# Cache loads issued two steps ahead with a fourth buffer, and the out-projection's steps in another order

## The chip, the cores and the metric

The kernel runs on the 8 cores of one Trainium2 chip, each with the same program and its own data. The metric is the device time in microseconds of the slowest core. TensorE multiplies matrices and transposes, VectorE and ScalarE do elementwise work, GpSimd adds and issues the transfers that convert f32 to bf16 on the way, and SyncE issues the others. Each engine works off its own instructions in the order in which the program emits them, and waits on semaphores for the others.

## The reference

One decoder layer for a prompt (4 sequences of 4096) and for 128 samples of 8 tokens with KV caches. Cut to what matters:

```
z = x @ w_in                                   # conv B | conv C | conv h | q,k,v of three groups | gates
yc = gb * causal_depthwise_conv3(gc * hc)      # 512 wide
# attention: three head groups, (window, dilation) = (128,1), (512,4), (2048,16);
# samples attend to their caches (128, 512, 2048 rows of k and v) and to their own 8 tokens
ya = sum_g softmax_g(lse_g) * out_g
mixed = sig(ga) * (yc @ w_conv_out) + sig(gb) * (ya @ w_attn_out)
x1 = layer_norm(ALPHA * x + mixed @ w_o, ln1_g, ln1_b)
x2 = layer_norm(ALPHA * x1 + square(relu(x1 @ w_up)) @ w_down, ln2_g, ln2_b)
```

The new caches are returned too: copies of the old ones moved by 8 rows, with the new rows behind.

## The kernel before

A core has 2048 prompt tokens and 16 samples (128 tokens), together T = 2176 tokens, 17 tiles of 128. They are worked in five blocks, four of 512 tokens and one of 128. The stages follow one another: transposed input, attention of the prompt, conv with the samples' attention woven in, mixing with the gates, out-projection with the first layer norm, and the FFN with the second.

**Conv and samples.** The outer loop has four chunks i of 128 conv channels; at the head of each, `load(w, wcv[i])` puts its weights in one of two slots by GpSimd's queue (768 KB as bf16). The inner loop has the five blocks; each has three groups of 8 matmuls (proj_fm, L409; a group has 128 columns in the fifth block) and a chain on ScalarE and VectorE that ends with L851. Behind each block `sample_step()` does, for its number s from 0 to 17: sample_A(s), sample_B(s-1) and sample_C(s-2). A step is thus a conv block and the sample work behind it. sample_A issues the three transfers of a sample's cache to a slot KV[n % 3] on GpSimd's queue, transposes 26 blocks of keys (L716) through PSUM banks that the conv groups use too, and copies them out (L722, L724). sample_B has the scores (L736), the exponential and the masks. sample_C has the product with the values (L755) from the same slot; for each fourth sample it also reduces the four and transposes the result (L765). A transfer into a slot waits until the sample_C that last read it is done. SyncE issues a copy of about 1 MB of old cache for every sixth call of proj_fm (copy_some).

**Out-projection.** Its loop runs over k from 0 to NT + 1 (NT = 17), with b_s3(k-2), b_s2(k-1), b_s1(k) in that order. b_s1 has 16 matmuls (L964), VectorE's sum with the input (L966) and ln_stats (L929 to L934, with the square root on ScalarE at L932). b_s2 has ln_apply: the activation on ScalarE (L938), the multiplication on VectorE (L940), the addition on GpSimd (L941). b_s3 casts to bf16 on ScalarE (L976), transposes 8 blocks (L979) and copies them out (L981). The input tiles xm come in by SyncE, three slots.

Every operation is recorded by one Tracker; its `_wait` puts a wait in front of an instruction for every buffer that it reads or writes, so the order of the emitting code is the order on each engine. Transfers are recorded at L135.

## Time and profile before

| | us |
|---|---|
| the two runs | 1944.96 and 2075.41, median 2010.18 |
| the profiled execution | 1943.29 |
| its span on the slowest core (core 7) | 1942.3 |
| spans of the eight cores | 1908.4 to 1942.3 |
| TensorE busy with matmuls | 1323.4 (68%) |
| VectorE busy | 759.6 (39%) |
| ScalarE busy | 497.2 (26%) |
| GpSimd busy | 260.8 (13%) |

The engines' names in the rows are PE (TensorE's matmuls), PEld (its weight loads), DVE (VectorE), ACT (ScalarE), POOL (GpSimd), SP (SyncE). Busy time of TensorE counts matmuls with modelled ends. "out<-in" gives a row's tensors; arena is the one on-chip buffer from which all tiles are cut, ps the PSUM banks, c the caches. In brackets stands how long the engine was idle before the row and what ended that.

### The profile page before, as it was taken

The numbers are of one execution on the slowest core, as the hardware profiler recorded it, in microseconds if no ns is written. First come the engines' busy times: TensorE is split into PE (matmuls) and PEld (weight loads), VectorE is DVE, ScalarE is ACT, GpSimd is POOL, SyncE is SP. The second block draws the span as 40 slices with busy tenths as digits, with TensorE's granted clock in tenths as the row PEclk, the third lists the DMA queues.
The fourth block names the chain that finished last, engine by engine and source line by source line (L and its number), as shares of the span: only waits on it lengthen the run. The fifth ranks groups of instructions, "written<-read, shape, count | busy, mean of one in ns | idle before, by whom it ended". The sixth has DMA issues, their size and how long they took to land.

```text
span 1942.3 us, 25314 instructions; the slowest of 8 cores (1908.4 to 1942.3 us)
## 1 busy us (share of the span) xinstructions
PE 1323.4 (68%) x8184; PEld 693.2 (36%) x8184; DVE 759.6 (39%) x1325; ACT 497.2 (26%) x1065; POOL 260.8 (13%) x238
## 2 busy tenths in 40 slices
PE   2429768676671646464679964554499999999851
PEld 2315424434430333343334431222244444444320
DVE  0103324343243313222224432443166555666676
ACT  1201352432446312221123321333111221111222
POOL 2213405013001011111000000222000000000133
PEclk9989858658655878777789986887699999999876
DMA  8985302533224876868355535221943454542222
GB/s 143 114 94 100 49 16 58 93 99 124 96 96 65 143 124 116 120 119 131 79 83 109 76 105 133 87 108 54 194 109 82 92 126 113 130 84 69 76 87 87
DMA packets 123716, 193.58 MB, mean 100 GB/s; under 512 B 58754, under 2 KB 106370, under 8 KB 121540
## 3 DMA queue, kind: packets, MB, share of 16 engines
q0 software_dynamic: 106880, 73.78, 29.2%
q1 hardware_dynamic: 16708, 118.19, 18.6%
q8 instruction: 69, 1.13, 0.3%
q14 instruction: 59, 0.48, 0.1%
HBM read 250.44 MB, written 102.57 MB: 182 GB/s over the span
## 4 chain that ended last, share of the span: by engine, by line
PE 53%; DMA 21%; DVE 9%; issue 7%; ACT 5%; POOL 3%; DVEq 0%; ACTq 0%; POOLq 0%; SPq 0%
PE ps L409 12%; PE ps L1010 11%; PE ps L1024 11%; DMA arena<-c 9%; PE ps L964 4%; PE ps L613 2%; DMA arena<-wqk 2%; PE ps L716 2%; PE ps L582 2%; DMA arena<-xm 2%; DMA arena<-xp 2%; PE ps L531 2%; PE ps L755 2%; ACT arena L596 2%; PE ps L890 1%
## 5 line engine op out<-in xcount | busy, mean ns | idle before, releaser
L409 PE MATMUL ps<-arena 128*128 128x512 bf16 (+1 forms) x1696 | 349.3, 367 | 42.7 <-DMA arena<-wqk 39.0
L1010 PE MATMUL ps<-arena 128*128 128x512 bf16 (+1 forms) x1280 | 242.7, 352 | 32.6 <-DMA arena<-wup 24.0
L1024 PE MATMUL ps<-arena 128*128 128x512 bf16 x1088 | 248.6, 390 | 22.3 <-DVE arena L1030 16.3
L409 PEld LDWEIGHTS ps<-arena 128*128 128x128 bf16 x1696 | 160.9, 104 | 218.2 <-issue 75.0
L1015 ACT ACTIVATE arena<-ps 128x512 f32<-128x512 f32 (+1 forms) x160 | 82.0, 532 | 385.3 <-PE ps L1010 375.0
L1030 DVE TENSOR_TENSOR arena<-ps,arena 128x512 f32<-128x512 f32 x238 | 163.5, 690 | 36.0 <-PE ps L1024 30.0
L1010 PEld LDWEIGHTS ps<-arena 128*128 128x128 bf16 x1280 | 116.6, 99 | 159.5 <-issue 39.9
L1016 DVE TENSOR_TENSOR arena<-arena 128x512 bf16<-128x512 f32 (+1 forms) x160 | 101.3, 648 | 170.0 <-ACT arena L1015 169.1
L1024 PEld LDWEIGHTS ps<-arena 128*128 128x128 bf16 x1088 | 107.3, 100 | 159.9 <-issue 41.7
L716 PE MATMUL ps<-arena 128*128 128x128 bf16 x416 | 45.4, 302 | 122.2 <-DMA arena<-c 115.8
L941 POOL TENSOR_TENSOR arena<-arena 128x1024 f32<-128x1024 f32 x34 | 80.4, 2366 | 325.2 <-DVE arena L940 325.2
L605 DVE TENSOR_TENSOR arena<-arena 128x256 bf16<-128x256 bf16 (+1 forms) x138 | 47.1, 344 | 165.1 <-ACT arena L596 163.7
L613 PE MATMUL ps<-arena 128*64 128x128 bf16 x384 | 67.2, 307 | 64.1 <-DVE arena L605 64.0
L964 PE MATMUL ps<-arena 128*128 128x512 bf16 x272 | 87.9, 495 | 29.8 <-DMA arena<-wo 29.8
L596 ACT ACTIVATE arena<-ps 128x128 bf16<-128x128 f32 (+1 forms) x276 | 86.3, 319 | 83.7 <-PE ps L582 68.1
L582 PE MATMUL ps<-arena 32*128 32x128 bf16 (+1 forms) x552 | 83.1, 390 | 12.4 <-ACT arena L553 12.4
L716 PEld LDWEIGHTS ps<-arena 128*128 128x128 bf16 x416 | 41.3, 142 | 129.1 <-issue 129.1
L397 POOL TENSOR_TENSOR arena<-arena 128x512 bf16<-128x512 f32 (+3 forms) x36 | 40.0, 1112 | 289.8 <-DVE arena L394 288.5
L613 PEld LDWEIGHTS ps<-arena 128*64 128x64 bf16 x384 | 36.5, 149 | 117.2 <-issue 117.1
L376 PE MATMUL ps<-arena 128*128 128x128 bf16 x264 | 33.4, 306 | 60.8 <-DMA arena<-xp 35.3
L722 ACT COPY arena<-ps 128x512 bf16<-128x512 bf16 x64 | 34.1, 532 | 151.8 <-PE ps L716 131.2
L979 PE MATMUL ps<-arena 128*128 128x128 bf16 x136 | 13.2, 255 | 86.2 <-ACT arena L976 86.2
(123 smaller groups left out, 1443.6 us busy)
## 6 DMA issues: line engine op xcount, KB each, us to landing
arena<-c POOLq DMA_DIRECT2D x16, 1024.0 KB, 12.1
kv512s<-c SPq DMA_DIRECT2D x16, 1008.0 KB, 5.7
kv2048s<-c SPq DMA_DIRECT2D x16, 1008.0 KB, 5.8
arena<-xm SPq DMA_DIRECT2D x17, 512.0 KB, 6.6
y<-arena SPq DMA_DIRECT2D x17, 512.0 KB, 2.7
arena<-c POOLq DMA_DIRECT2D x16, 512.0 KB, 7.8
arena<-wup POOLq DMA_DIRECT2D x8, 1024.0 KB, 11.1
arena<-wdn POOLq DMA_DIRECT2D x8, 1024.0 KB, 12.1
```

The lines of the kernel that those rows point to most:

```text
L409: (lambda e, kc=kc: e.matmul(ps[bk][:, 0:n], wslot.ap[:, j, kc, :], xsrc[:, kc, t0:t0 + n], start=(kc == 0), stop=(kc == KC - 1)))
L582: (lambda e, hf=hf: e.matmul(ps[bk][:, 0:ncols], ksrc[32 * h:32 * h + 32, hf, ksl], qT[32 * h:32 * h + 32, hf, qsl], start=(hf == 0), stop ...
L596: tr.op("act", lambda e: e.activation(P[:, hh, 0:ncols], ps[bk][:, 0:ncols], AF.Exp, scale=SCALE), reads=(psb[bk],), writes=(P_b,))
L613: fns.append(lambda e, h=h, hh=hh, first=first: e.matmul(ps[bk][0:64, h * 128:(h + 1) * 128], vsrc[:, h * 64:(h + 1) * 64], P[:, hh, qi * ...
L716: fns.append(lambda e, qi=qi, src=src: e.transpose(pbf[:, qi * 128:(qi + 1) * 128], src, identb))
L941: tr.op("pool", lambda e: e.tensor_tensor(dst, dst, lnt.ap[:, 1, :], ALU.add), reads=tuple(dst_bufs) + (lnt.b,), writes=tuple(dst_bufs))
L964: tr.group("pe", [(lambda e, f=f: e.matmul(ps[bk][:, :], mixT[:, f, tsl], Wo.ap[:, f, cs_], start=(f == 0), stop=(f == 7))) for f in range ...
L1010: tr.group("pe", [(lambda e, kc=kc: e.matmul(ps[bk][:, 0:n], wu.ap[:, kc, fi * 128:(fi + 1) * 128], x1T[:, kc, t0:t0 + n], start=(kc == 0) ...
L1015: tr.op("act", lambda e: e.activation(r_[:, 0:n], ps[bk][:, 0:n], AF.Relu), reads=(psb[bk],), writes=(r_b,))
L1016: tr.op("dve", lambda e: e.tensor_tensor(hidT[:, fi, t0:t0 + n], r_[:, 0:n], r_[:, 0:n], ALU.mult), reads=(r_b,), writes=(hid_b[bi],))
L1024: tr.group("pe", [(lambda e, fi=fi: e.matmul(ps[bk][:, :], hidT[:, fi, tsl], wd.ap[:, fi, cs_], start=(fi == 0), stop=(fi == 3))) for fi i ...
L1030: tr.op("dve", lambda e: e.tensor_tensor(X1[:, tt, cs_], ps[bk][:, :], X1[:, tt, cs_], ALU.add), reads=(X1_b[tt], psb[bk]), writes=(X1_b[t ...
```

## The change

It has two parts.

First, the transfers of a sample's cache leave sample_A and form sample_D. KV has four slots in place of three. sample_D(0) and sample_D(1) are emitted ahead of the conv loop, and sample_step emits sample_D(i+2) behind sample_C(i-2).

Second, the out-projection's work is cut into four: b_tr (transposes and copy out), b_gb (multiplication and addition of the layer norm), b_mm (matmuls, sum, statistics, and now the normalising activation) and b_cast (the cast). The loop has one step more.

```diff
-        KV = [Slot("kvg%d" % i, ar.alloc(BF16, 13, 520)) for i in range(3)]
+        KV = [Slot("kvg%d" % i, ar.alloc(BF16, 13, 520)) for i in range(4)]
...
-        def sample_A(n):
-            kv = KV[n % 3]
-            KTu, KTu_b = KTu2[n % 2], KTu2_b[n % 2]
+        def sample_D(n):
+            kv = KV[n % 4]
             srcs = [caches[0][n].rearrange("(p b) c -> p b c", b=1),
...
                     tr.dma("pool", kv.sem, dstv, srcs[g])
             kv.b.w = {kv.sem: tr.cnt[kv.sem]}
             kv.b.r = {}
+
+        def sample_A(n):
+            kv = KV[n % 4]
+            KTu, KTu_b = KTu2[n % 2], KTu2_b[n % 2]
...
             if 0 <= i - 2 < NSEQ:
                 sample_C(i - 2)
+            if i + 2 < NSEQ:
+                sample_D(i + 2)
+
+        sample_D(0)
+        sample_D(1)
...
-        def b_s1(tt):
+        def b_tr(tt):
...
+        def b_gb(tt):
+            dst, dst_bufs = X1[:, tt, :], (X1_b[tt],)
+            tr.op("dve", lambda e: e.tensor_tensor(dst, dst, lnt.ap[:, 0, :], ALU.mult), reads=dst_bufs + (lnt.b,), writes=dst_bufs)
+            tr.op("pool", lambda e: e.tensor_tensor(dst, dst, lnt.ap[:, 1, :], ALU.add), reads=dst_bufs + (lnt.b,), writes=dst_bufs)
+
+        def b_mm(tt):
...
             ln_stats(pre, (pre_b,), tt)
...
+            tr.op("act", lambda e: e.activation(X1[:, tt, :], pre, AF.Identity, bias=lns[:, 15:16], scale=lns[:, 14:15]),
+                  reads=(pre_b, lns_b), writes=(X1_b[tt],))
+
+        def b_cast(tt):
...
-        for k in range(NT + 2):
-            if 0 <= k - 2 < NT:
-                b_s3(k - 2)
-            if 0 <= k - 1 < NT:
-                b_s2(k - 1)
-            if k < NT:
-                b_s1(k)
+        for j in range(NT + 3):
+            if 0 <= j - 3 < NT:
+                b_tr(j - 3)
+            if 0 <= j - 1 < NT:
+                b_gb(j - 1)
+            if j < NT:
+                b_mm(j)
+            if 0 <= j - 2 < NT:
+                b_cast(j - 2)
```

GpSimd's queue at the start of the conv stage, as a piece of the difference; each three rows with c are one sample's cache (128, 512 and 2048 rows), wcv is a chunk's weights:

```order
 L397 TENSOR_TENSOR arena<-arena 128x128
 L398 TENSOR_TENSOR arena<-arena 128x128
+L135 DMA arena<-c 128x512
+L135 DMA arena<-c 128x4x512
+L135 DMA arena<-c 128x8x512
+L135 DMA arena<-c 128x512
+L135 DMA arena<-c 128x4x512
+L135 DMA arena<-c 128x8x512
 L135 DMA arena<-wcv 128x24x128
 L135 DMA arena<-c 128x512
```

Two samples' caches now stand ahead of the first chunk's weights, which stood first.

GpSimd's queue of the kernel before around the second chunk's weights; s_d_kvg is a slot's semaphore, and s_pe the wait for a sample_C. The first rows are sample 3's load and sample 4's:

```order
L135 DMA arena<-c 128x512 [waits s_d_kvg0,s_pe]
L135 DMA arena<-c 128x4x512
L135 DMA arena<-c 128x8x512
L135 DMA arena<-c 128x512 [waits s_d_kvg1,s_pe]
L135 DMA arena<-c 128x4x512
L135 DMA arena<-c 128x8x512
L135 DMA arena<-wcv 128x24x128
L135 DMA arena<-c 128x512 [waits s_d_kvg2,s_pe]
```

The same place of the changed kernel, with sample 5's and sample 6's loads ahead of the weights:

```order
L135 DMA arena<-c 128x512 [waits s_d_kvg1,s_pe]
L135 DMA arena<-c 128x4x512
L135 DMA arena<-c 128x8x512
L135 DMA arena<-c 128x512 [waits s_d_kvg2,s_pe]
L135 DMA arena<-c 128x4x512
L135 DMA arena<-c 128x8x512
L135 DMA arena<-wcv 128x24x128
L135 DMA arena<-c 128x512 [waits s_d_kvg3,s_pe]
```

The load right ahead of the weights waited for sample_C(1), and waits now for sample_C(2), the last one of the chunk's fifth block.

ScalarE's queue of the kernel before in two tiles of the out-projection: square root (L932), cast (L976), copy out (L981), activation (L938):

```order
L932 ACTIVATE arena<-arena 128x1 [waits s_dve]
L976 CAST arena<-arena 128x1024 [waits s_pool]
L981 COPY arena<-ps 128x8x128 [waits s_pe]
L938 ACTIVATE arena<-arena 128x1024 [waits s_dve]
L932 ACTIVATE arena<-arena 128x1 [waits s_dve]
L976 CAST arena<-arena 128x1024 [waits s_pool,s_act]
L981 COPY arena<-ps 128x8x128 [waits s_pe]
L938 ACTIVATE arena<-arena 128x1024 [waits s_dve]
```

And of the changed kernel: square root (L939), activation (L991), cast (L996), copy out (L967):

```order
L939 ACTIVATE arena<-arena 128x1 [waits s_dve]
L991 ACTIVATE arena<-arena 128x1024 [waits s_dve]
L996 CAST arena<-arena 128x1024 [waits s_pool]
L967 COPY arena<-ps 128x8x128 [waits s_pe]
L939 ACTIVATE arena<-arena 128x1 [waits s_dve]
L991 ACTIVATE arena<-arena 128x1024 [waits s_dve]
L996 CAST arena<-arena 128x1024 [waits s_pool,s_act]
L967 COPY arena<-ps 128x8x128 [waits s_pe]
```

The current tile's activation now stands between its square root and the cast of an earlier tile, for which TensorE's next transposes wait.

## Rows read from the trace of the kernel before

**Rows 1.** The page's costly groups: busy us, mean ns, idle before, releaser

```profile
L716 PE MATMUL ps<-arena 128*128 128x128 bf16 x416 | 45.4, 302 | 122.2 <-DMA arena<-c 115.8
L979 PE MATMUL ps<-arena 128*128 128x128 bf16 x136 | 13.2, 255 | 86.2 <-ACT arena L976 86.2
```

**Rows 2.** Stages: window, us, busy PE, PEld, DVE, ACT, POOL, clock, DMA, GB/s

```profile
612.00:962.00 350.00, 196.52 (x1744) 130.23 (x1744) 89.50 (x184) 86.56 (x204) 40.35 (x52) 0.77 0.73 118
1176.00:1362.00 186.00, 98.36 (x408) 42.20 (x408) 75.57 (x136) 58.79 (x69) 40.06 (x18) 0.78 0.26 90
```

**Rows 3.** Timeline (start us, us, row, idle before), TensorE, a sample's transposes

```profile
803.15 2.93 PE L716 MATMUL ps<-arena 128*128 128x128 bf16 x26 [14.65 <-DMA arena<-c]
```

**Rows 4.** Timeline, GpSimd's issues in the conv stage

```profile
612.75 1.45 POOL L135 DMA_DIRECT2D arena<-wcv  x1 [134.46 <-DVE arena L660]
...
787.61 2.17 POOL L135 DMA_DIRECT2D arena<-c  x3 [17.20 <-PE ps L409]
789.76 1.43 POOL L135 DMA_DIRECT2D arena<-wcv  x1
809.34 2.17 POOL L135 DMA_DIRECT2D arena<-c  x3 [18.14 <-PE ps L755]
```

**Rows 5.** Timeline, TensorE, transposes of a sample whose load had landed

```profile
667.60 1.17 PE L716 MATMUL ps<-arena 128*128 128x128 bf16 x18 [2.71 <-DVE arena L851]
```

**Rows 6.** Transfers: rates of 612:652 and 731:748 in 40 slices; a load's largest

```profile
GB/s 0 0 66 0 71 132 136 121 141 121 105 101 153 162 154 150 147 154 156 157 150 157 159 146 155 168 137 166 171 160 174 133 108 102 115 512 663 0 1 10
...
GB/s 0 0 0 10 89 202 109 137 202 207 200 214 200 195 212 207 210 207 202 214 207 205 210 205 149 15 0 0 0 0 0 0 0 0 0 0 0 0 1388 1079
...
arena<-c POOLq DMA_DIRECT2D x16, 1024.0 KB, 12.1
```

**Rows 7.** Timeline, boundaries of chunks; last row: weights' transfer, us to landing

```profile
626.37 0.35 PE L813 MATMUL ps<-arena 128*128 128x2 bf16 x8 [39.26 <-ACT arena L672]
...
707.42 2.02 PE L755 MATMUL ps<-arena 128*32 128x257 bf16 x16
...
711.13 5.35 PE L409 MATMUL ps<-arena 128*128 128x512 bf16 x24
...
786.99 1.51 PE L409 MATMUL ps<-arena 128*128 128x128 bf16 x24
...
790.37 0.29 DVE L851 TENSOR_TENSOR arena<-ps,arena 128x128 bf16<-128x128 f32 x1
...
806.85 1.93 PE L755 MATMUL ps<-arena 128*32 128x257 bf16 x16
...
813.66 6.91 PE L409 MATMUL ps<-arena 128*128 128x512 bf16 x24
...
arena<-wcv POOLq DMA_DIRECT2D x1, 768.0 KB, 17.5
```

**Rows 8.** Timeline, a steady tile of the out-projection

```profile
1260.43 5.30 PE L964 MATMUL ps<-arena 128*128 128x512 bf16 x16
...
1268.30 0.21 DVE L931 BATCH_NORM_AGGREGATE arena<-arena 128x2 f32<-128x12 f32 x1
1268.60 0.29 ACT L932 ACTIVATE arena<-arena 128x1 f32<-128x1 f32 x1 [5.76 <-DVE arena L931]
1268.80 1.03 ACT L976 CAST arena<-arena 128x1024 bf16<-128x1024 f32 x1
...
1269.27 0.16 DVE L934 SCALAR_TENSOR_TENSOR arena<-arena 128x1 f32<-128x1 f32 x1
...
1270.09 0.61 PE L979 MATMUL ps<-arena 128*128 128x128 bf16 x8 [4.35 <-ACT arena L976]
```

**Rows 9.** Timeline, the out-projection's first tiles and its end

```profile
1187.65 0.16 DVE L934 SCALAR_TENSOR_TENSOR arena<-arena 128x1 f32<-128x1 f32 x1
1188.18 1.24 ACT L938 ACTIVATE arena<-arena 128x1024 f32<-128x1024 f32 x1 [0.90 <-DVE arena L934]
...
1205.02 1.48 DVE L966 SCALAR_TENSOR_TENSOR arena<-arena,ps 128x512 f32<-128x512 f32 x2 [4.75 <-DMA arena<-xm]
...
1361.85 0.91 POOL L135 DMA_DIRECT2D arena<-wup  x1 [3.24 <-PE ps L979]
```

More of the change, by code:

```diff
@@ L657, in build_program @@
         BOFF = (0, 1, 5)
-        KV = [Slot("kvg%d" % i, ar.alloc(BF16, 13, 520)) for i in range(3)]
-        for i in range(3):
+        KV = [Slot("kvg%d" % i, ar.alloc(BF16, 13, 520)) for i in range(4)]
+        for i in range(4):
             tr.op("dve", lambda e, i=i: e.memset(KV[i].ap[:, :, 512:513], 1.0), writes=(KV[i].b,))
@@ L744, in sample_C @@
         def sample_C(n):
-            kv = KV[n % 3]
+            kv = KV[n % 4]
             nl = n % 4
@@ L951, in build_program @@
         NT = T // 128
-        def b_s1(tt):
+        def b_tr(tt):
+            tsl = slice(tt * 128, (tt + 1) * 128)
+            xb_, xbb = x1b[tt % 2], x1b_b[tt % 2]
+            bk = next_bank()
+            pbf = ps[bk][:].bitcast(BF16)
+            tr.group("pe", [(lambda e, kc=kc: e.transpose(pbf[:, kc * 128:(kc + 1) * 128], xb_[:, kc * 128:(kc + 1) * 128], identb))
+                            for kc in range(KC)], reads=(xbb, cb), writes=(psb[bk],))
+            tr.op("act", lambda e: e.copy(x1T[:, :, tsl], pbf.rearrange("p (a b) -> p a b", a=KC)), reads=(psb[bk],), writes=(x1T_b[tt],))
+        def b_gb(tt):
[3 more added lines that the diff above has]
+        def b_mm(tt):
             if tt % 2 == 0:
@@ L968, in b_s1 @@
             ln_stats(pre, (pre_b,), tt)
-        def b_s2(tt):
-            ln_apply(pre3[tt % 3], (pre3_b[tt % 3],), X1[:, tt, :], (X1_b[tt],), tt)
-        def b_s3(tt):
-            tsl = slice(tt * 128, (tt + 1) * 128)
+            lns, lns_b = lns3[tt % 3], lns3_b[tt % 3]
+            tr.op("act", lambda e: e.activation(X1[:, tt, :], pre, AF.Identity, bias=lns[:, 15:16], scale=lns[:, 14:15]),
+                  reads=(pre_b, lns_b), writes=(X1_b[tt],))
+        def b_cast(tt):
             xb_, xbb = x1b[tt % 2], x1b_b[tt % 2]
             tr.op("act", lambda e: e.copy(xb_, X1[:, tt, :]), reads=(X1_b[tt],), writes=(xbb,))
-            bk = next_bank()
-            pbf = ps[bk][:].bitcast(BF16)
-            tr.group("pe", [(lambda e, kc=kc: e.transpose(pbf[:, kc * 128:(kc + 1) * 128], xb_[:, kc * 128:(kc + 1) * 128], identb))
-                            for kc in range(KC)], reads=(xbb, cb), writes=(psb[bk],))
-            tr.op("act", lambda e: e.copy(x1T[:, :, tsl], pbf.rearrange("p (a b) -> p a b", a=KC)), reads=(psb[bk],), writes=(x1T_b[tt],))
-        for k in range(NT + 2):
-            if 0 <= k - 2 < NT:
-                b_s3(k - 2)
-            if 0 <= k - 1 < NT:
-                b_s2(k - 1)
-            if k < NT:
-                b_s1(k)
+        for j in range(NT + 3):
[7 more added lines that the diff above has]
+                b_cast(j - 2)
         tr.pop(); ar.pop()
```

## The prediction

> **What bounds the kernel now.** I began with the page's table of costly groups: TensorE is busy 68% of the span, so the question is where it waits. Two of its groups wait for long, and they are the two places that the change touches: the transposes of the sample caches at L716 stand behind 115.8 us of waiting for cache loads, those of the out-projection at L979 behind 86.2 us of waiting for ScalarE's cast at L976 [rows 1]. The table by stages gives the frames: conv and samples 612 to 962 us, out-projection 1176 to 1362 us, with a mean clock of 0.77 and 0.78 of full speed, so that some of the work in both runs at 1.2 GHz [rows 2].
>
> In the conv stage the timeline shows how a wait comes about. TensorE reaches the transposes of a sample and idles for a load, here for 14.65 us [rows 3]; over the 15 samples that wait, 115.8 us are 7.7 us each [rows 1]. That load was not issued late in the program: GpSimd's queue holds little else, so it issues the load of sample n as soon as sample_C(n-3) frees the slot, 0.56 us after those matmuls end (808.78 to 809.34) [rows 4, 7]. Three slots thus already give one step of lead. When nothing is waited for, the first 8 transposes go at once (8 take 0.61 us, rows 8), then TensorE waits 2.71 us for VectorE's L851, which holds the shared PSUM bank, and 18 more take 1.17 us [rows 5]. After a wait for a load, all 26 run at the lower clock, 2.93 us [rows 3].
>
> In the out-projection the timeline is regular. One tile has 16 matmuls in 5.30 us, a gap of 4.35 us, and 8 transposes in 0.61 us. What ends the gap is the cast of the tile before, and the cast stands in ScalarE's row behind the square root of the current tile (0.29 us from 1268.60, the cast from 1268.80) [rows 8]. The chain in each tile is: matmuls, VectorE's sums and statistics, square root, cast, transposes, next matmuls.
>
> **Part 1, the cache loads.** The fourth slot changes the release from sample_C(n-3) to sample_C(n-4), one step earlier. The largest of a load's three transfers lands 12.1 us after its issue [rows 6], a step without waits takes roughly as long, so two steps of lead should cover nearly every load. The 15 waits of 115.8 us go [rows 1]. In 13 of these steps VectorE's wait of 2.71 us appears in their place (35 us), and the transposes take 0.61 + 1.17 us in place of 2.93 (15 us back) [rows 3, 5]. Net: -115.8 + 35 - 15 = **-96 us**.
>
> But GpSimd issues in order, and the conv weights use the same queue. At the start two cache loads now stand ahead of the first weights. A load is 1.70 MB as written (1024 KB in the largest transfer, 512 and 128 KB in the others, by their shapes), the weights are 768 KB, together 4.2 MB, and the row of rates, in steps of 1 us from 612, sums to that at about 645 us; the first matmul came at 626.37 [rows 6, 7]. With about 1 us to the first matmul, and nothing else for TensorE to do: **+19.5 us**. If the two loads ran at the 207 GB/s of a lone load, 3.4 MB would cost 16.4 us; at 150 GB/s 22.7 us [rows 6].
>
> Later the weights of the next chunk are due exactly when they are issued. Before, five loads stood between the first and second weights, too, but the last was sample 4's, released by sample_C(1) one step before the boundary. Now the last is sample 6's, released by sample_C(2), which is the last work of that step. The trace has the pair: cache load issued 787.61, weights issued 789.76 and landed 17.5 us later, so 19.65 us after the first issue and, with 0.56 us in front, 20.2 us after the releasing matmuls [rows 4, 7]. The boundary itself takes TensorE 1.7 us (709.44 to 711.13), or 4.9 us where a group of four samples closes (808.78 to 813.66) [rows 7]. The second weights: 20.2 - 1.7 = 18.5 us. The third, behind sample 11 and released by sample_C(7), which closes a group: 20.2 - 4.9 = 15.3 us. The fourth stand behind sample 15, released by sample_C(11), a short step early. That gives 3.2 us for the closing group (4.9 - 1.7), 7.7 us for the 128-column step (3.7 us to the end of L851, from 786.99 to 790.66, then 1.17 us of transposes, about 0.9 of scores, as 806.85 - 803.15 - 2.93 leaves and an overlap hides, and 1.93 of sample_C), and 1.7 us for the boundary: 20.2 - 12.6 = 7.6 us. Sum: **+41 us**. After such waits the conv matmuls start at the lower clock; the block at 813.66 took 6.91 us where 5.35 is the full-speed value, 1.6 us [rows 7]. I take 2 us for each of the three: **+6 us**.
>
> Part 1 is then -96 + 19.5 + 41 + 6 = **-29.5 us**. Its bounds: -10 us if loads queue behind each other at 150 GB/s (3.1 us more on each of some six loads, with the copies between them), and -50 us if the weights land 14 us after the release, as the first needed no more than 13.6 us from its issue at 612.75 to the first matmul, with nothing ahead [rows 4, 7]: 6 us less in three places.
>
> A row bears on the rate. A load alone moves 207 GB/s, three at once with all cores starting together about 155 GB/s [rows 6]; these count bytes written as bf16, so 310 GB/s are read. After the change the stage moves 16 loads, four times the weights and eight copies of about 1 MB before the last load, some 39 MB, in about 280 us, 140 GB/s, below the lower rate, and I charge nothing more. The Trainium skill (HBM Reference, Specifications) puts a core's share with both cores of a pair streaming at 358 GB/s. By that, 78 MB read or moved would need 218 us, also less than the stage; a stage bound by transfers is thus unlikely either way.
>
> **Part 2, the out-projection.** The change moves the transposes one step later but also puts the cast behind the normalising activation of the current tile in ScalarE's row. TensorE's transposes still wait for a cast of the step before, and that cast now comes after more work. Worked from the steady tile: the small VectorE operation that activation needs starts 1269.27 and ends 1269.43; the activation takes 1.24 us [rows 9], and ScalarE's next operation begins about 0.1 us before the end of the one before (1268.80 against 1268.89) [rows 8]. Between VectorE's end and ScalarE's start lie 0.1 us (1268.51 to 1268.60, before the square root) to 0.37 us (1187.81 to 1188.18 in the first tile) [rows 9]. The cast then begins 1270.67 to 1270.94 in place of 1268.80: 1.87 to 2.14 us later. I take 1.9 us, as nothing but a semaphore separates them.
>
> How often? The first three tiles now run their matmuls without transposes between them, but VectorE cannot finish tile 2 before its input arrives (1205.02, a wait of 4.75 us for xm) [rows 9]; nothing is gained there. From tile 3 to tile 16 each of 14 tiles starts 1.9 us later than the one before it gained: **+26.6 us**. GpSimd's addition and VectorE's multiplication lie beside the matmuls as before. At the end one cast and one set of transposes (1.03 + 0.61 us) come to lie beside the last addition, against 1.9 us of later activation; between -2 and +2 us, I take **-0.5 us**. The FFN weights are still released by the last transposes (1361.85) [rows 9], so the whole delay goes to the end.
>
> **Sum.** 1943.3 - 29.5 + 26.6 - 0.5 = **1940 us**, against the profiled execution's 1943.3. The two runs shown differ much (1945 and 2075, median 2010); the profiled one agrees with the lower, and I forecast for executions of that kind. Two parts of nearly 30 us each cancel.
>
> **The rivals.**
> *The clock in the out-projection, slower.* The gap grows from 4.35 to about 6.2 us, with 5.3 us of matmuls. At full speed 24 such matmuls take 5.35 us [rows 7], so 16 would take 3.6 us; 5.30 us means that about eight of them ran at 1.2 GHz, while the transposes ran fast [rows 8]. If everything in a tile ran slow, matmuls would take 7.1 us and the transposes 0.9 (26 of them take 2.93 us, rows 3): 2.1 us more, in 14 tiles 29 us, so 1969 us. It decides once it costs over 0.2 us a tile, since the forecast is only 3 us below before. For it: the mean clock of 0.78 shows that gaps of 4.35 us already cost speed [rows 2]. Against it: after a wait of 14.65 us, three times as long, 2.93 us of transposes ran slowly, but sample_C's 16 matmuls 3.7 us later took 1.93 us, which is full speed [rows 3, 7]. The Trainium skill (TensorE: Matmul & The Clock Gate, What's actually happening) says that half rate is the default and activity lifts it; by that rule longer gaps bring this rival, and the 1969 us would be its time too. Chance 0.15, of which a third, together with a conv gain at its lower bound, passes +2%.
>
> *The out-projection gets its gap back, faster.* If what held the cast were really the addition on GpSimd, a step more of distance would remove the gap of 4.35 us: -61 us in 14 tiles, 1943.3 - 29.5 - 61 = 1853 us. Against it: in the steady tile the cast follows the square root at once, with no wait of its own [rows 8], and the order on ScalarE is explicit. Chance 0.05.
>
> *The weights come in time.* If the boundaries cost nothing, part 1 is -96 + 19.5 = -76.5 us, and the time 1943.3 - 76.5 + 26.1 = 1893 us. The order of the queue speaks against it. Chance 0.06.
>
> *Transfers bind.* If all loads run at the contended rate and the lead does not cover them, part 1 gives nothing or -10 us: 1943.3 - 5 + 26 = 1964 us. For it: nearly every wait now is for a transfer, and the copies share the engines. Chance 0.12.
>
> **How the numbers follow.** The forecast as worked out, 1915 to 1955 us, has 0.62. Two per cent, 39 us, is about what a measurement of this kernel can tell from no change. The faster cases reach 1904 us only in the second and third rival (0.11) and at the far end of the forecast (0.03): faster 0.14. Slower needs 1982 us: the clock rival with a weak part 1, and some of the transfer rival: 0.10. Within 2%: 0.76. The range must take in the clock and the transfer rivals and stops short of the two fast ones: 1905 to 1972 us.
>
> **What would show it.** In the profile after: waits for cache loads at the transposes nearly gone and two to three waits of 7 to 18 us for the conv weights, at each new chunk; the first conv matmul some 19 us later; in the out-projection a gap of about 6.2 us before each tile's transposes, ended by the cast, and a tile's period of about 12 us in place of 10.1. I am wrong if the gap shrinks, if the slow part of each tile grows, or if cache waits stay.

## The result, and the profile after

The changed kernel takes 1970.2 us (median of 12 runs, 1962 to 2039), the kernel before 1949.9 us on the same chips (11 runs). The ratio is 1.011, with a 95% interval of 1.008 to 1.014: about 21 us slower. The forecast was 3 us faster. The time lies inside the forecast's range, on the other side of no change. Some executions of every kernel, here one of each of the two, were slower at a lower granted clock; the ratios here and below leave those out.

The times of three stages tell most of it. I cut each core's trace at four of GpSimd's issues (the first load of the conv stage, `wco`, `wo`, and the first `wup` after it) and take the mean over the eight cores. The mixing stage between conv and out-projection isn't touched.

| us | conv and samples | mixing | out-projection |
|---|---|---|---|
| before | 346.5 | 185.8 | 209.1 |
| after | 337.2 | 185.4 | 243.4 |
| difference | -9.3 | -0.4 | +34.3 |
| forecast | -29.5 | 0 | +26.1 |

Together +24.6 us in the profiled executions, 21 us in the timed ones. Both parts came out worse than forecast, the first by 20 us, the second by 8.

The page's costly groups of the kernel after, the two that wait in these stages (busy us, mean ns, idle before, releaser):

```profile
L965 PE MATMUL ps<-arena 128*128 128x128 bf16 x136 | 17.2, 306 | 112.4 <-ACT arena L996 93.0
...
L820 PE MATMUL ps<-arena 128*128 128x2 bf16 x32 | 1.4, 165 | 107.8 <-DMA arena<-wcv 107.8
```

L965 is what L979 was [rows 1]: its idle time grew from 86.2 to 112.4 us, and the same 136 transposes are busy for 17.2 us in place of 13.2. The sample transposes (L716 before, L719 now) have left the list. In their place stands L820, the first matmul of each conv chunk, which waits for the weights `wcv`. TensorE's waits in the conv stage (core 0: us in total, times, longest):

```profile
PE ps L820 <- DMA arena<-wcv: 107.8, 4, 60.5
PE ps L719 <- DVE arena L858: 38.4, 15, 3.1
...
PE ps L719 <- DMA arena<-c: 4.7, 1, 4.7
```

and the same core of the kernel before:

```profile
PE ps L716 <- DMA arena<-c: 109.0, 13, 12.9
...
PE ps L716 <- DVE arena L851: 6.4, 3, 2.7
```

So the waits for caches are nearly gone, as forecast, and VectorE's wait of about 2.7 us has come in their place in nearly every step that has a sample. The four waits for weights, one at each chunk (timeline, TensorE, core 0; the first includes the time before the stage):

```profile
653.06 0.35 PE L820 MATMUL ps<-arena 128*128 128x2 bf16 x8 [60.45 <-DMA arena<-wcv]
...
737.99 0.35 PE L820 MATMUL ps<-arena 128*128 128x2 bf16 x8 [20.79 <-DMA arena<-wcv]
...
830.47 0.35 PE L820 MATMUL ps<-arena 128*128 128x2 bf16 x8 [17.10 <-DMA arena<-wcv]
...
907.27 0.35 PE L820 MATMUL ps<-arena 128*128 128x2 bf16 x8 [9.49 <-DMA arena<-wcv]
```

GpSimd's issues show why. At the start six transfers of two caches stand ahead of the weights. At the second chunk sample 6's load waits for TensorE's sample_C(2), and the weights stand behind it (the trace names L862 as releaser, the small transpose that follows sample_C(2) at once). The load before, sample 5's, had been issued only 7.8 us earlier (708.87 to 716.68):

```profile
618.52 4.37 POOL L135 DMA_DIRECT2D arena<-c  x6 [134.14 <-DVE arena L660]
622.87 1.43 POOL L135 DMA_DIRECT2D arena<-wcv  x1
...
708.87 2.17 POOL L135 DMA_DIRECT2D arena<-c  x3 [11.65 <-PE ps L409]
716.68 2.17 POOL L135 DMA_DIRECT2D arena<-c  x3 [5.64 <-PE ps L862]
718.83 1.43 POOL L135 DMA_DIRECT2D arena<-wcv  x1
```

The weights issued at 718.83 let the first matmul run at 737.99, 21.3 us after the load ahead of them was issued.

Steady tiles of the out-projection on core 0, TensorE and then ScalarE:

```profile
1217.74 1.01 PE L965 MATMUL ps<-arena 128*128 128x128 bf16 x8 [6.21 <-ACT arena L996]
1218.55 5.82 PE L985 MATMUL ps<-arena 128*128 128x512 bf16 x16
1230.57 1.01 PE L965 MATMUL ps<-arena 128*128 128x128 bf16 x8 [6.21 <-ACT arena L996]
...
1367.48 1.01 PE L965 MATMUL ps<-arena 128*128 128x128 bf16 x8 [6.36 <-DVE arena L971]
```

```profile
1227.22 0.30 ACT L939 ACTIVATE arena<-arena 128x1 f32<-128x1 f32 x1 [7.37 <-DVE arena L938]
1228.14 1.24 ACT L991 ACTIVATE arena<-arena 128x1024 f32<-128x1024 f32 x1 [0.62 <-DVE arena L941]
1229.29 1.03 ACT L996 CAST arena<-arena 128x1024 bf16<-128x1024 f32 x1
```

In [rows 8] the gap is 4.35 us and the cast stands right behind the square root. Now the activation lies between them, and the cast starts 2.07 us after the square root (1229.29 - 1227.22) in place of 0.20. The gap is 6.21 us. A tile takes 12.48 us ((1367.48 - 1217.74) / 12) in place of 10.1: 2.4 us more, of which the gap is 1.86.

### The profile page after: what moved, and what is told of

Its sections match the earlier page's. It is cut to its first block, busy times and chain, and to the rows that moved or that the text cites. A ratio compares the mean times of both kernels' runs of the same rounds, so it can differ in the third digit from the quotient of the medians.

```text
span 1969.6 us, 25317 instructions; the slowest of 8 cores (1934.4 to 1969.6 us)
## 1 busy us (share of the span) xinstructions
PE 1328.5 (67%) x8184; PEld 687.7 (35%) x8184; DVE 759.3 (39%) x1326; ACT 496.2 (25%) x1065; POOL 261.7 (13%) x238
## 4 chain that ended last, share of the span: by engine, by line
PE 55%; DMA 17%; DVE 10%; issue 8%; ACT 6%; POOL 2%; DVEq 0%; ACTq 0%; POOLq 0%; SPq 0%
PE ps L409 15%; PE ps L1027 11%; PE ps L1041 10%; DMA arena<-wcv 4%; PE ps L985 4%; DMA arena<-wqk 3%; PE ps L613 2%; PE ps L582 2%; DMA arena<-xp 2%; DMA arena<-xm 2%; PE ps L531 2%; PE ps L758 2%; DMA arena<-wo 2%; ACT arena L596 1%; PE ps L897 1%
## 5 line engine op out<-in xcount | busy, mean ns | idle before, releaser
L409 PE MATMUL ps<-arena 128*128 128x512 bf16 (+1 forms) x1696 | 357.9, 373 | 42.5 <-DMA arena<-wqk 40.3
L1027 PE MATMUL ps<-arena 128*128 128x512 bf16 (+1 forms) x1280 | 242.0, 352 | 34.1 <-DMA arena<-wup 25.5
L1041 PE MATMUL ps<-arena 128*128 128x512 bf16 x1088 | 249.4, 392 | 21.7 <-DVE arena L1047 16.5
L409 PEld LDWEIGHTS ps<-arena 128*128 128x128 bf16 x1696 | 163.0, 105 | 224.5 <-issue 85.4
L1027 PEld LDWEIGHTS ps<-arena 128*128 128x128 bf16 x1280 | 116.3, 99 | 160.8 <-issue 40.7
L1041 PEld LDWEIGHTS ps<-arena 128*128 128x128 bf16 x1088 | 107.4, 100 | 160.1 <-issue 41.5
L965 PE MATMUL ps<-arena 128*128 128x128 bf16 x136 | 17.2, 306 | 112.4 <-ACT arena L996 93.0
L582 PE MATMUL ps<-arena 32*128 32x128 bf16 (+1 forms) x552 | 83.3, 391 | 12.1 <-ACT arena L553 12.1
L135 POOL DMA_DIRECT2D arena<-c x48 | 34.7, 729 | 366.1 <-PE ps L758 203.2
L376 PE MATMUL ps<-arena 128*128 128x128 bf16 x264 | 33.4, 306 | 63.3 <-DMA arena<-xp 37.2
L820 PE MATMUL ps<-arena 128*128 128x2 bf16 x32 | 1.4, 165 | 107.8 <-DMA arena<-wcv 107.8
L393 DVE TENSOR_TENSOR arena<-ps,arena 128x512 f32<-128x512 f32 (+1 forms) x36 | 22.1, 614 | 126.3 <-PE ps L409 118.9
L987 DVE SCALAR_TENSOR_TENSOR arena<-arena,ps 128x512 f32<-128x512 f32 x34 | 23.4, 688 | 120.4 <-PE ps L985 115.3
## 6 DMA issues: line engine op xcount, KB each, us to landing
arena<-c POOLq DMA_DIRECT2D x16, 1024.0 KB, 14.6
```

The lines of the kernel that those rows point to most:

```text
L409: (lambda e, kc=kc: e.matmul(ps[bk][:, 0:n], wslot.ap[:, j, kc, :], xsrc[:, kc, t0:t0 + n], start=(kc == 0), stop=(kc == KC - 1)))
L582: (lambda e, hf=hf: e.matmul(ps[bk][:, 0:ncols], ksrc[32 * h:32 * h + 32, hf, ksl], qT[32 * h:32 * h + 32, hf, qsl], start=(hf == 0), stop ...
L1027: tr.group("pe", [(lambda e, kc=kc: e.matmul(ps[bk][:, 0:n], wu.ap[:, kc, fi * 128:(fi + 1) * 128], x1T[:, kc, t0:t0 + n], start=(kc == 0) ...
L1041: tr.group("pe", [(lambda e, fi=fi: e.matmul(ps[bk][:, :], hidT[:, fi, tsl], wd.ap[:, fi, cs_], start=(fi == 0), stop=(fi == 3))) for fi i ...
```

## The experiments

Ratios are against the kernel before on the same chip, with their 95% intervals; us are medians. Stage times are the mean of the eight cores, cut as above, each from one profiled execution. Kernels with the same out-projection (after, e2, e3, e5, e6, e12) gave 237.1 to 243.4 us for it, and those with the same conv stage as the changed kernel (after, e1, e4, e7, e8) 334.0 to 338.7 us, so a difference of a few us between two stages says nothing.

### Each part alone

e1 has the changed samples with the old out-projection, e2 the old samples with the changed out-projection:

```diff
 # e1: b_s1, b_s2, b_s3 and their loop as before; sample_D and KV[4] as changed
 # e2: KV[3] and the load in sample_A as before; b_tr, b_gb, b_mm, b_cast as changed
```

> The first part of the change alone (four slots, loads issued two steps ahead), with the out-projection of before. If the two parts act apart, and the conv stage lost 346.5 - 337.2 = 9.3 us on the mean of eight cores as the two profiles say, this is 9 us faster than before, near 1940 us, ratio 0.995. If the loads' new placing also disturbs later stages, or if the stage's gain was given back elsewhere, it is at 1950 us or above.

> The second part alone (the out-projection in four pieces), with the sample loads of before. If the out-projection is where the time went, this is 32 us slower than before (183.4 us from first matmul to the FFN's first weights became 215.9 us), near 1982 us, ratio 1.016. If the clock in the out-projection depends on what ran ahead of it, or the loss came from the conv stage, it is closer to before, under 1965 us.

e1: 0.993 (0.990 to 0.996), 1937.1 against 1948.8 us; conv stage 337.4, out-projection 209.8. e2: 1.014 (1.009 to 1.019), 1978.3 us; conv stage 349.2, out-projection 241.5. The parts add up: by the ratios -13 and +28 us make +15, the whole change +21, within the intervals. The loads gain, but less than half of what was forecast; the out-projection's part alone is slower than the kernel before.

### Why the loads gain so little: the weights in the same queue

e5 mends the start only, e6 the three later chunks only, e3 both (its edit is shown). The first weights go ahead of the caches, and the next chunk's weights are issued behind a chunk's second block, three steps before they are needed:

```diff
-        sample_D(0)
-        sample_D(1)
...
-            load(w, wcv[i].rearrange("s (kc p) c -> p s kc c", p=128))
+            if i == 0:
+                load(w, wcv[0].rearrange("s (kc p) c -> p s kc c", p=128))
+                sample_D(0)
+                sample_D(1)
...
                 sample_step()
+                if bi == 1 and i + 1 < 4:
+                    load(wcv_s[(i + 1) % 2], wcv[i + 1].rearrange("s (kc p) c -> p s kc c", p=128))
```

> The changed kernel, with the conv weights' transfers in other places of GpSimd's queue: the first chunk's ahead of samples 0 and 1, the next chunk's two steps into the chunk before. If the weights' place is what ate the gain, 21.6 us at the start and about 47 us at three boundaries come back, less the cache waits that then appear, so 45 to 65 us off 1970: 1905 to 1925 us. If the conv stage is bound by transfers and the boundaries only gave the loads time to catch up, the waits for weights turn into waits for caches and the time stays within 15 us of 1970.

> The changed kernel with one half of the weights' edit: the first chunk's weights ahead of samples 0 and 1, the later ones where the change left them. The first conv matmul comes some 21 us earlier (11 us after the first issue in place of 32). If that is time on the path, 15 to 21 us less than the changed kernel, about 1952 us on the scale of 1970. If the loads that now land later take it back as waits at the first samples, under 10 us are left.

> The other half: samples 0 and 1 stay ahead of the first weights, and each later chunk's weights are issued two steps into the chunk before. The three waits at the boundaries, together about 47 us, go. With all edits together 36 us of the conv stage were gained of the 68 us of both waits. If the start is worth its 20 us, this is worth 15 us, about 1955 us; if the start is given back as waits and the boundaries carry the gain, it is worth 30 us or more, 1940 us or below.

| | ratio | us | conv stage | from after | waits for caches, mean of the cores |
|---|---|---|---|---|---|
| after | 1.011 | 1970.2 | 337.2 | | 2.7 |
| e5, start | 1.003 (1.001 to 1.006) | 1950.5 | 324.3 | -12.9 | 11.7 |
| e6, later chunks | 0.989 (0.984 to 0.994) | 1922.2 | 302.5 | -34.7 | 25.1 |
| e3, both | 0.991 (0.987 to 0.994) | 1934.9 | 301.4 | -35.8 | 43.6 |

The later waits for weights were 48.8 us a core (20.79 + 17.10 + 9.49 on core 0), and e6 gets 34.7 of them back. The start came 21.6 us later than before the change; e5 gets 12.9 back. Both together get back 35.8 us, where I had expected 45 to 65, and e3's ratio is no better than e6's. The last column says where the rest went: what TensorE no longer waits for weights, it waits in part for caches that have not landed. Between e6 and e3 the first matmul comes 21 us sooner, and the waits for caches grow by 18.5 us. On core 3 of e3: the waits in the conv stage, one such step, and the stage (window, us, busy PE, PEld, DVE, ACT, POOL, clock, DMA share, GB/s):

```profile
PE ps L719 <- DMA arena<-c: 54.1, 7, 14.5
```

```profile
788.09 2.93 PE L719 MATMUL ps<-arena 128*128 128x128 bf16 x26 [14.54 <-DMA arena<-c]
```

```profile
615.00:925.00 310.00, 193.07 (x1744) 123.36 (x1744) 88.74 (x181) 85.84 (x204) 40.40 (x53) 0.81 0.91 134
```

The wait of 14.54 us is of the kind of [rows 3], with four slots and two steps of lead. The DMA engines are busy 91% of this stage, where before they were busy 73% [rows 2]. So the lead alone no longer decides; how fast the transfers land does.

### Who crowds the loads: the copies

Beside the loads, SyncE copies caches from DRAM to DRAM in this stage, one of about 1 MB for every sixth call of proj_fm, ten in all. e12 is e3 with no copies in this stage; those left over are issued at the kernel's end:

```diff
-        pf_every[0] = 6
+        pf_every[0] = 1000
```

> The kernel with the weights ahead, and SyncE's copies of old caches left out of the conv stage: they are issued behind all other work at the end, which costs there. To be read in the conv stage alone: it took about 301 us with 33 to 54 us of waits for caches. If the copies crowd the loads, the waits fall by half or more and the stage is near 280 us; if the loads of the eight cores crowd each other, the waits stay.

The conv stage took 267.4 us in place of e3's 301.4, and the waits for caches fell from 33 to 54 us a core to at most 9.6. The issues' section of the page, us from issue to landing of a load's largest transfer, e3:

```profile
arena<-c POOLq DMA_DIRECT2D x16, 1024.0 KB, 21.7
```

and e12:

```profile
arena<-c POOLq DMA_DIRECT2D x16, 1024.0 KB, 15.3
```

The mean of the eight cores' medians is 21.1 and 14.0 us. On the page of the kernel before it is 12.1 us [rows 6], and in the kernel after:

```profile
arena<-c POOLq DMA_DIRECT2D x16, 1024.0 KB, 14.6
```

The whole kernel was no faster than e3, 1942.2 us in one run: ten copies now stand at the kernel's end, issued from 1892 us on behind the last outputs (core 2). What the run shows is the price of the copies in this stage, 34 us, from one profiled execution of each kernel, and that loads of eight cores without copies leave next to no wait. The stage with all loads and weights in time and no copies, 267 us, is the shortest that any run here has shown. Whether the copies could lie elsewhere at no cost wasn't tried.

### The out-projection: what the gap is made of

e4 changes only the order of two calls, so that ScalarE meets the cast, ready long ago, before the current tile's square root and activation:

```diff
-            if j < NT:
-                b_mm(j)
             if 0 <= j - 2 < NT:
                 b_cast(j - 2)
+            if j < NT:
+                b_mm(j)
```

> The changed kernel with one line of the out-projection's loop moved: the cast of tile j-2 is emitted ahead of the matmuls, square root and activation of tile j. If ScalarE's order is what holds TensorE, the gap of 6.2 us goes and a tile takes about 5 us of VectorE's work (two sums, two statistics, one multiplication, three small ones) in place of 12.5, so 14 x 7 = 100 us less: about 1870 us. If the input tiles' transfers or GpSimd's addition bind next, a tile takes 7 to 9 us and the time is 1900 to 1930. If the gap were set by the addition, it would stay at 1970.

0.971 (0.967 to 0.975), 1893.4 us, 23 us above the first case of the expectation; out-projection 160.8 us in place of 243.4. Core 6, three engines, in order of time:

```profile
1253.15 0.61 PE L965 MATMUL ps<-arena 128*128 128x128 bf16 x8 [1.14 <-DVE arena L987]
...
1253.59 3.62 PE L985 MATMUL ps<-arena 128*128 128x512 bf16 x16
...
1258.73 1.04 ACT L996 CAST arena<-arena 128x1024 bf16<-128x1024 f32 x1
1259.18 1.47 DVE L987 SCALAR_TENSOR_TENSOR arena<-arena,ps 128x512 f32<-128x512 f32 x2
...
1260.04 0.85 PE L965 MATMUL ps<-arena 128*128 128x128 bf16 x8 [2.83 <-DVE arena L987]
```

A tile takes 6.89 us (1260.04 - 1253.15), and what ends TensorE's short idle time is now VectorE's sum L987, which frees a bank, not the cast. Moving the cast is worth 82.6 us in this stage: it undoes the change's loss of 34.3 us and lets 48.3 us more go. How much of that is the cast's place and how much the additional step, e7 and e11 below help to tell.

e7 keeps the change's steps and puts the activation back to the head of b_gb, where it ran before the change:

```diff
         def b_gb(tt):
+            tr.op("act", lambda e: e.activation(X1[:, tt, :], pre, AF.Identity, ...))
             tr.op("dve", lambda e: e.tensor_tensor(dst, dst, lnt.ap[:, 0, :], ALU.mult), ...)
...
             ln_stats(pre, (pre_b,), tt)
-            tr.op("act", lambda e: e.activation(X1[:, tt, :], pre, AF.Identity, ...))
```

> The changed kernel, with the normalising activation put back to where it was before, ahead of the multiplication in the next step; transposes and cast stay in their new places. If the activation ahead of the cast is what lengthened the gap, the gap returns from 6.21 to about 4.35 us and the tile to some 10.1 us, so the stage from 216 to about 183 us and the time from 1970 to about 1938 us. If the later transposes or the longer loop cost the time, it stays near 1970.

0.992 (0.988 to 0.996), 1929.1 against 1941.0 us, the gain of e1; out-projection 209.2 us, as before the change (209.1). Core 0, ScalarE and TensorE:

```profile
1265.89 0.29 ACT L939 ACTIVATE arena<-arena 128x1 f32<-128x1 f32 x1 [5.76 <-DVE arena L938]
1266.09 1.03 ACT L997 CAST arena<-arena 128x1024 bf16<-128x1024 f32 x1
```

```profile
1267.38 0.61 PE L965 MATMUL ps<-arena 128*128 128x128 bf16 x8 [4.35 <-ACT arena L997]
```

The gap of 4.35 us is back although the transposes come a step later. So the distance by itself changes nothing, and the activation's place, with what the longer gap does to the clock, is the whole loss.

### The clock in the out-projection

After the change the 16 matmuls of a tile take 4.54 to 6.03 us and all transposes 1.01 us (core 0), and the granted clock of the stage is 0.68 of full speed; before, it is 0.78 [rows 2]. e8 fills the gap with 20 matmuls of mixT and Wo into a free bank whose result nothing reads:

```diff
+            bk = next_bank()
+            tr.group("pe", [(lambda e, f=f: e.matmul(ps[bk][:, :], mixT[:, f % 8, tsl], Wo.ap[:, f % 8, 0:512], start=(f == 0), stop=(f == 19)))
+                            for f in range(20)], reads=(mb, Wo.b), writes=(psb[bk],))
             ln_stats(pre, (pre_b,), tt)
```

> The changed kernel with 20 extra matmuls of 512 columns behind each tile's 16, into a PSUM bank that nothing reads, so that TensorE has work in most of the gap of 6.2 us. If half-speed stretches after the gap are the part of the loss that I did not charge, the 16 matmuls go from 5.4 us to about 3.6 and the transposes from 1.0 to 0.6 us, and with the same chain behind them a tile takes 12.5 - 2.2 = 10.3 us: 30 us less, about 1940 us, although TensorE does more. If the clock plays no part, or the extra work is itself in the way, the time is 1970 us or above.

0.994 (0.991 to 0.996), 1931.8 us; out-projection 209.5 us in place of 243.4. Core 5:

```profile
1259.81 0.61 PE L965 MATMUL ps<-arena 128*128 128x128 bf16 x8 [1.78 <-ACT arena L999]
1260.26 3.62 PE L985 MATMUL ps<-arena 128*128 128x512 bf16 x16
1263.71 4.48 PE L990 MATMUL ps<-arena 128*128 128x512 bf16 x20
1269.98 0.61 PE L965 MATMUL ps<-arena 128*128 128x128 bf16 x8 [1.79 <-ACT arena L999]
```

The granted clock of this stage is now 0.90 (core 5, 1140 to 1350 us). The chain still holds: 4.48 us of extra matmuls and 1.79 us of idle time make 6.27 us, about the 6.21 of after. What has gone is the slow part: the 16 useful matmuls take 3.62 us, full speed, and the transposes 0.61. With 20 more matmuls a tile takes 10.17 us and not 12.48. The lower clock thus costs the changed kernel 2.3 us a tile, in 14 tiles 32 us; the stage got 33.9 us shorter. In the kernel before it cost 1.7 us a tile (5.30 - 3.62), so most of it is no loss of the change. The Trainium skill (TensorE: Matmul & The Clock Gate, What's actually happening) says that half rate is the default state, left by activity; this pair of rows agrees, as adding work is what raised the speed.

### The order of before, with an early cast

e11 is the kernel before with the cast taken out of b_s3 and put behind b_s2 of the tile before, ahead of the current tile's square root. If the order on ScalarE is what counts, it gains without any further step, but the cast then meets GpSimd's addition (L941 here):

```diff
         def b_s3(tt):
-            tr.op("act", lambda e: e.copy(xb_, X1[:, tt, :]), reads=(X1_b[tt],), writes=(xbb,))
...
                 b_s2(k - 1)
+                b_cast(k - 1)
             if k < NT:
```

> The kernel before, with its three slots and its three stages, and only the cast taken out of the third stage and emitted behind the addition of the same tile, ahead of the next square root. If the cast's place behind the square root set the gap, TensorE's transposes no longer wait for the statistics, but for activation, multiplication, addition and cast of their own tile: transposes 0.6, copy 1.0, activation 1.2, multiplication 1.2, addition 2.35, cast 1.0 and hand-overs about 1 us give 8.4 us a tile in place of 10.1, so 24 us less than before, about 1925 us. If the gap was set by something else, 1949 us.

0.983 (0.979 to 0.987), 1910.9 us, 14 us less than expected (the kernel before took 1941.0 us beside it); out-projection 181.6 us. Core 4, ScalarE, two tiles running:

```profile
1256.71 1.04 ACT L984 CAST arena<-arena 128x1024 bf16<-128x1024 f32 x1 [3.96 <-POOL arena L941]
...
1265.22 1.04 ACT L984 CAST arena<-arena 128x1024 bf16<-128x1024 f32 x1 [3.96 <-POOL arena L941]
```

That is 8.5 us a tile, 8.4 expected, and the cast waits for GpSimd's addition of its own tile. The order gives 27.5 us of stage without any further step. e4 has 20.8 us more: it adds the step of distance, by which the addition is long done when the cast comes (1252.52 + 2.36 against 1258.73 on core 6), and the activation's early place. The two were not taken apart.

### The better version

e9 is e3 and e4 together: weights ahead, cast first.

> The changed kernel with both edits that paid: the weights' transfers ahead (35 us alone) and the cast ahead of the matmuls (77 us alone). If they act on stages that do not touch, the sum of both holds: 1970 - 112 = 1858 us, ratio to before about 0.953. If the earlier end of the conv stage lines the cores up for later transfers, part of it is lost, and the time is over 1870 us.

0.948 (0.943 to 0.953), 1843.1 us: 5.2% below the kernel before and 6.2% below the changed one. Its stages are 295.7, 187.8 and 156.7 us, together 101 us less than before, which is the 5.2%. The parts add up; 1858 us and a ratio of 0.953 were expected.

e10 asks whether e9's out-projection could be shortened by letting VectorE take the sums ahead of the layer norm's multiplication, b_gb(j - 1) behind b_mm(j):

```diff
-            if 0 <= j - 1 < NT:
-                b_gb(j - 1)
             if 0 <= j - 2 < NT:
                 b_cast(j - 2)
             if j < NT:
                 b_mm(j)
+            if 0 <= j - 1 < NT:
+                b_gb(j - 1)
```

> The version with both edits, and in the out-projection the multiplication of tile j-1 emitted behind tile j's statistics. There a tile took 6.9 us, and VectorE waited in it for the activation and could not start the next sums before its multiplication. If that chain sets the tile, VectorE now goes from tile to tile with its own 5.3 us of work, 1.5 us less in 14 tiles, about 20 us: 1822 us on the scale of 1843. If GpSimd's addition, the cast behind it or the input tiles bind, it stays at 1843 us or gets slower.

It could not: out-projection 176.3 us in place of 156.7. The ratio is 0.953 (0.949 to 0.957), 1856.8 us, which is not clear of e9's ratio. ScalarE and VectorE of core 4:

```profile
1206.95 1.04 ACT L999 CAST arena<-arena 128x1024 bf16<-128x1024 f32 x1 [1.54 <-POOL arena L975]
```

```profile
1214.11 1.48 DVE L990 SCALAR_TENSOR_TENSOR arena<-arena,ps 128x512 f32<-128x512 f32 x2 [4.26 <-DMA arena<-xm]
```

The multiplication, moved late, makes GpSimd's addition late, and the cast, which heads ScalarE's row, waits for it; at other tiles the sum waits for its input xm. I had looked at VectorE alone. How much each of the two adds was not taken apart.

## Why the prediction was wrong

The mechanisms were found, both new waits and the longer gap; the sign was lost in the sizes. The forecast was -29.5 + 26.1, a difference of 3 us between two parts that came out 20 and 8 us off, and a small error in either turns it. The steps that failed are four terms: the cache waits taken from the largest core, the landing time of the later weights, the credit for the clock in the conv stage, and the out-projection's clock, put at nothing. That 1970 us lies within 1905 to 1972 is no merit of the sum, which gave 1940: the upper bound was set for the rivals. The terms, in the prediction's order, with means of the eight cores:

| step | forecast | measured |
|---|---|---|
| waits for caches end | -115.8 | -107.7 (110.4 to 2.7) |
| VectorE's wait appears | +35 | +32.3 (6.0 to 38.3) |
| first weights late | +19.5 | +21.6 (10.9 to 32.5) |
| later weights late | +41 | +48.8 |
| the clock: transposes back at full speed, conv matmuls at the lower one (measured: the remainder) | -15 + 6 | -4.3 |
| part 1 | -29.5 | -9.3 |
| part 2, 14 tiles | +26.6 | +33 (14 x 2.38) |
| the out-projection's ends | -0.5 | +1 |

**The cache waits, mis-sized by 8 us.** 115.8 us was the profiled page's own core, the one with the longest waits; the eight cores had 106 to 116, 110.4 in the mean, and 2.7 us remained. On core 7 itself, from which all rows of the forecast come, the conv stage went from 351.6 to 335.1 us, -16.5 us: cache waits -111.3, VectorE's wait +31.7, first weights +22, later weights +44.4, the rest -3.3. Even there 13 us are missing, and the out-projection cost 34.0 us.

**The later weights, mis-sized by 8 us.** 18.5, 15.3 and 7.6 us were forecast; core 0 shows 20.79, 17.10 and 9.49, the mean of the cores 21.1, 19.0 and 8.6. The mechanism and even the order of sizes are right. The step that failed is the landing time, taken from one pair of issues of the kernel before. There the two cache loads ahead of the weights were issued 19.4 us apart (17.20 + 2.17) [rows 4], and on all cores 17.5 to 21.1 us; the weights landed 13.5 to 17.5 us after their issue, so the pair's 17.5 was even the longest of 24. After the change no wait for a cache stretches the steps, and the two loads come closer together: at 13 of the 24 boundaries 7.8 to 9.3 us apart, and there the weights took 18.9 to 23.6 us to land; at the other 11, with 11.6 to 14.2 us between the loads, 15.4 to 18.6 us. Of the loads' largest transfer the median went from 12.1 [rows 6] to 14.6 us. The sentence "I charge nothing more" for transfers was the error: a mean rate below the highest one seen does not say that a burst, whose end is waited for, takes no longer. e3 and e12 show it more strongly, with 21.7 and 15.3 us for the same transfer with and without the copies. The share of 358 GB/s that the Trainium skill (HBM Reference, Specifications) gives a core was compared in the same averaged way and was no better a guide to a landing time. Which part of the path fills is not shown by any run here, only that loads land later beside copies and beside each other.

**The clock in the conv stage, mis-sized by 5 us.** I credited 15 us, since without a wait for a load the transposes would run at 0.61 + 1.17 us [rows 5]. Rows of two steps of the kernel after, timeline of core 0:

```profile
775.22 0.61 PE L719 MATMUL ps<-arena 128*128 128x128 bf16 x8 [0.24 <-DVE arena L848]
778.54 1.46 PE L719 MATMUL ps<-arena 128*128 128x128 bf16 x18 [2.71 <-DVE arena L858]
780.78 2.84 PE L758 MATMUL ps<-arena 128*32 128x257 bf16 x16
...
868.02 2.08 PE L719 MATMUL ps<-arena 128*128 128x128 bf16 x18 [2.71 <-DVE arena L858]
```

The first 8 run as credited. The 18 behind VectorE's wait take 1.17 us in some steps and 1.4 to 2.08 in most, and sample_C's matmuls at L758 up to 3.2 us, where [rows 7] has 1.93 to 2.02 (up to 2.9 elsewhere in that stage). Busy times by line say how it adds up, in the mean of the eight cores: the transposes fell from 44.2 to 34.6 us, 9.6 in place of 15; the conv matmuls at L409 grew by 3.9 us (98.5 to 102.4), less than the 6 charged; and sample_C's matmuls, for which nothing was charged, grew by 3.6 us (35.7 to 39.3). Together that is -2.1 us, near the remainder of -4.3 and far from the -9 of the forecast. The whole busy time of TensorE in the stage fell only from 196.5 us [rows 2] to:

```profile
618.50:957.20 338.70, 193.59 (x1744) 121.22 (x1744) 88.34 (x181) 85.13 (x204) 40.34 (x53) 0.78 0.80 122
```

**Part 2's gap was right.** 1.87 to 2.14 us later was the working, 1.86 us is measured (6.21 - 4.35), ended by the cast, as the prediction asked to see. e7 shows that the activation's place is the cause, e4 that moving the cast ahead is a remedy.

**Part 2's clock term was left out.** It was set as a rival with 2.1 us a tile and a chance of 0.15, and the forecast itself held nothing for it, although it was written that the sign would turn at 0.2 us a tile. It cost 0.5 us a tile: the matmuls begin 0.81 us after the transposes (1217.74 to 1218.55), where at full speed it is 0.45 (1259.81 to 1260.26 in e8), and the 16 matmuls 5.46 us in the mean (12.48 - 6.21 - 0.81) in place of 5.30. That is a quarter of the rival's price, 7 us in the stage. The argument against it, that sample_C ran at full speed 3.7 us after one long wait in the conv stage, compared a single gap with one that comes back in every tile. e8 makes the clock's part more than an argument: with the gap filled and the chain left as it is, the stage is 33.9 us shorter. The stage after the change (columns as above):

```profile
1142.00:1388.80 246.80, 103.02 (x408) 46.05 (x408) 76.78 (x136) 60.10 (x69) 40.68 (x18) 0.68 0.33 89
```

The same 408 matmuls are busy 103.0 us in place of 98.4 [rows 2].

**The other rivals.** The gap did not vanish: right, and by the reason given (e11 moves nothing but the cast and gains). The weights did not come in time: right. Transfers did not bind at the caches of the changed kernel, for which TensorE waits 2.7 us, though they lengthened the waits for weights; they do in e3, as soon as the weights are mended. That makes e3's own forecast (45 to 65 us) a miss of the same kind as above: a wait that is removed was counted in full, without asking what it had covered.

## What to carry to other kernels

An in-order queue is shared by all that it issues: when a prefetch is moved earlier, look for what stands behind it and who needs that at once, and put the transfer with the nearest need first. More distance between steps gained nothing while the operation that was ready stood in its engine's row behind one that was not; two swapped calls turned a 34 us loss into a 48 us gain. When a forecast is a difference of two sums of like size, take every term from the mean of the cores and give the side effects you can name their small value, not zero, as they decide the sign.

## What was unexpected of the hardware

- Work that nobody needs made the stage faster: 20 additional matmuls in each tile took the out-projection from 243.4 to 209.5 us, as the 16 useful ones went from 5.5 to 3.62 us and the transposes from 1.01 to 0.61 us.
- With a gap 1.86 us longer in each tile the granted clock of the whole stage was 0.68 in place of 0.78; with gaps of 4.35 us 8 of the 17 tiles' transposes took 0.61 us (before, core 7), with 6.21 us none did (after, core 0: 1.01 us in all).
- The copies from DRAM to DRAM held up the loads beside them, at a mean rate that I had taken for harmless: a cache's largest transfer landed after 21.7 us with them and 15.3 without, and the stage was 34 us shorter without them.
- Weights of 768 KB landed after 13.5 to 17.5 us when the two cache loads ahead of them were issued 17.5 to 21.1 us apart, and after 18.9 to 23.6 us when these were 7.8 to 9.3 us apart.
